# Memory keys, query projection, prompt cross attention and memory values in one block

### Which function is being tuned?

```python
def memory_kv(mem, mem_norm, w_xk, w_xv):
    B, M, _ = mem.shape
    mn = rms_norm(mem, mem_norm)
    return ((mn @ w_xk).reshape(B, M, X_HEADS, X_HEAD_DIM),
            (mn @ w_xv).reshape(B, M, X_HEADS, X_HEAD_DIM))

def cross_attend(hn, mem_k, mem_v, w_xq, w_xo):
    B, T, _ = hn.shape
    q = (hn @ w_xq).reshape(B, T, X_HEADS, X_HEAD_DIM)
    s = jnp.einsum('bthd,bmhd->bhtm', q, mem_k).astype(jnp.float32) * (X_HEAD_DIM ** -0.5)
    p = jax.nn.softmax(s, axis=-1).astype(mem_v.dtype)
    o = jnp.einsum('bhtm,bmhd->bthd', p, mem_v).reshape(B, T, X_HEADS * X_HEAD_DIM)
    return o @ w_xo
```

### Which lines change?

One block in place of two.

The memory block and the cross block become one. TensorE makes the four key parts with the turns between them, the query projection with the key transposes in its middle, the scores, then the four value parts with the transposes of the probabilities between them, and the output products. The value parts are made column half by column half; the output products use the banks 4 to 7 and then 0 to 3. SyncE issues the first expert tile at the block's start, the store of the keys and the four loads of cached keys after the fourth key part, and the store of the values, the load of the cached values and the load of the output weights after the last value part. The key and value weights have a semaphore each. The clearing of the semaphores stands behind the joint block, and the bias loads of the last block wait until the stores have landed.

```diff
-            sp.dma_start(wk, w_xk[0].rearrange("(k p) n -> p k n", p=P)).then_inc(wkv_loaded, 16)
+            sp.dma_start(wk, w_xk[0].rearrange("(k p) n -> p k n", p=P)).then_inc(wk_loaded, 16)
...
-        sp.dma_start(wv, w_xv[0].rearrange("(k p) n -> p k n", p=P)).then_inc(wkv_loaded, 16)
+        sp.dma_start(wv, w_xv[0].rearrange("(k p) n -> p k n", p=P)).then_inc(wv_loaded, 16)
...
-    kv_made, kv_moved, mk_turned = sem("kv_made"), sem("kv_moved"), sem("mk_turned")
-    with nc.Block() as block:
...
-    clear_semaphores()
-
     RING = 12
...
+    kv_made, kv_moved, mk_turned, mkT_ready = sem("kv_made"), sem("kv_moved"), sem("mk_turned"), sem("mkT_ready")
+    PARTS = ((0, 0), (0, 1), (1, 0), (1, 1), (0, 0), (1, 0), (0, 1), (1, 1))
     cx = {n: sem("cross_" + n) for n in ("q_made", "q_moved", "scored", "max", "exp", "probs", "turned", "pt_ready", "out", "out_moved")}
     with nc.Block() as block:
         @block.sync
         def _(sp):
+            fill(sp, 0, 0)
+            sp.wait_ge(kv_moved, 4)
+            store(sp, memk_prompt[0, 0].rearrange("(t p) h n -> p t (h n)", p=P), mk)
+            keys_stored[0] = n_stored[0]
+            for b in range(G):
+                sp.dma_start(Kx[:, b], cache_mem_k[0, b].rearrange("(s p) h n -> p s (h n)", p=P)).then_inc(kx_loaded[b], 16)
+            sp.wait_ge(kv_moved, 8)
+            store(sp, memv_prompt[0, 0].rearrange("(t p) h n -> p t (h n)", p=P), mv)
+            sp.dma_start(Vx, cache_mem_v[0, 0:G].rearrange("b (s p) h n -> p b s (h n)", p=P)).then_inc(vx_loaded, 16)
             sp.dma_start(wxo, w_xo[0].rearrange("(k p) n -> p k n", p=P)).then_inc(wxo_loaded, 16)
-            fill(sp, 0, 0)
 
         @block.tensor
         def _(pe):
+            def memory_part(i):
+                t, n = PARTS[i]
+                w = wk if i < 4 else wv
+                for k in range(KD):
+                    last = pe.matmul(ps[:, i % 4, :], memT[:, k, cols(t)], w[:, k, n * 512:(n + 1) * 512], start=(k == 0), stop=(k == KD - 1))
+                last.then_inc(kv_made, 1)
+
+            def probs_turned(h):
+                pe.wait_ge(cx["probs"], h + 1)
+                for q in range(2):
+                    for s in range(2):
+                        last = pe.transpose(ps[:, 4 + h, s * SEQ + q * P:s * SEQ + (q + 1) * P], scx[:, 2 * h + q, s * P:(s + 1) * P], ident)
+                last.then_inc(cx["turned"], 1)
+
+            pe.wait_ge(wk_loaded, 16)
+            for i in range(4):
+                memory_part(i)
+                if i < NT:
+                    turn(pe, i)
             pe.wait_ge(wxq_loaded, 16)
+            pe.wait_ge(x_emptied, 2 * NT)
             for c in range(KD):
-                if c >= 4:
+                if c < 4:
+                    pe.wait_ge(kv_moved, c + 1)
+                else:
                     pe.wait_ge(cx["q_moved"], c - 3)
                 for k in range(KD):
                     last = pe.matmul(ps[:, c % 4, 0:TOK], wxq[:, k, c * P:(c + 1) * P], xnT[:, k, :], start=(k == 0), stop=(k == KD - 1))
                 last.then_inc(cx["q_made"], 1)
+                if c == 3:
+                    for j in range(4):
+                        for k in range(2):
+                            for t in range(2):
+                                b = 2 * j + k
+                                last = pe.transpose(ps[:, 4 + j, (2 * k + t) * P:(2 * k + t + 1) * P], mk[:, t, b * P:(b + 1) * P], ident)
+                        last.then_inc(mk_turned, 1)
             pe.wait_ge(cx["q_moved"], KD)
             for h in range(H):
+                pe.wait_ge(mkT_ready, h + 1)
                 for q in range(2):
                     for k in range(2):
                         last = pe.matmul(ps[:, 4 + h, q * MEM:(q + 1) * MEM], qxT[:, 2 * h + k, q * P:(q + 1) * P], mkT[:, 2 * h + k, :], start=(k == 0), stop=(k == 1))
                 last.then_inc(cx["scored"], 1)
-            for h in range(H):
-                pe.wait_ge(cx["probs"], h + 1)
-                for q in range(2):
-                    for s in range(2):
-                        last = pe.transpose(ps[:, h, s * SEQ + q * P:s * SEQ + (q + 1) * P], scx[:, 2 * h + q, s * P:(s + 1) * P], ident)
-                last.then_inc(cx["turned"], 1)
+            pe.wait_ge(wv_loaded, 16)
+            memory_part(4)
+            probs_turned(0)
+            probs_turned(1)
+            memory_part(5)
+            probs_turned(2)
+            probs_turned(3)
+            memory_part(6)
+            memory_part(7)
             for k in range(KD):
-                pe.wait_ge(cx["pt_ready"], k // 2 + 1)
-                if k >= 4:
-                    pe.wait_ge(cx["out_moved"], k - 3)
+                pe.wait_ge(cx["pt_ready"], H)
+                pe.wait_ge(kv_moved, 6 if k < 4 else 8)
                 for s in range(2):
-                    last = pe.matmul(ps[:, 4 + k % 4, 0:SEQ], mv[:, s, k * P:(k + 1) * P], pTx[:, k // 2, s, :], start=(s == 0), stop=(s == 1))
+                    last = pe.matmul(ps[:, 4 + k if k < 4 else k - 4, 0:SEQ], mv[:, s, k * P:(k + 1) * P], pTx[:, k // 2, s, :], start=(s == 0), stop=(s == 1))
                 last.then_inc(cx["out"], 1)
 
         @block.scalar
         def _(act):
+            squares(act)
             act.wait_ge(stored, keys_stored[0])
             for c in range(KD):
                 act.wait_ge(cx["q_made"], c + 1)
+                if c == 0:
+                    act.wait_ge(mk_turned, 4)
                 nc.scalar.copy(qxT[:, c, :], ps[:, c % 4, 0:TOK]).then_inc(cx["q_moved"], 1)
             for h in range(H):
                 act.wait_ge(cx["max"], h + 1)
@@ -1741,13 +1727,32 @@
         def _(dve):
             link = lambda ins: dve_chain.link(dve, ins)
 
+            def part_out(i):
+                t, n = PARTS[i]
+                dve.wait_ge(kv_made, i + 1)
+                nc.vector.tensor_copy((mk if i < 4 else mv)[:, t, n * 512:(n + 1) * 512], ps[:, i % 4, :]).then_inc(kv_moved, 1)
+
             def negative_max(h):
                 dve.wait_ge(cx["scored"], h + 1)
                 m = small[:, 30 + 2 * h:32 + 2 * h]
                 link(nc.vector.tensor_reduce(m, ps[:, 4 + h, :].rearrange("p (q n) -> p q n", q=2), AX, ALU.max))
                 nc.vector.tensor_scalar(m, m, -X_SCALE, None, ALU.mult).then_inc(cx["max"], 1)
 
-
+            def probs_out(h):
+                dve.wait_ge(cx["turned"], h + 1)
+                nc.vector.tensor_copy(pTx[:, h, :, :].rearrange("p s n -> p (s n)"), ps[:, 4 + h, :]).then_inc(cx["pt_ready"], 1)
+
+            factors(dve)
+            scale(dve, 0)
+            for i in range(4):
+                if i < NT - 1:
+                    scale(dve, i + 1)
+                part_out(i)
+                if i < NT:
+                    take_out(dve, i)
+            for j in range(4):
+                dve.wait_ge(mk_turned, j + 1)
+                nc.vector.tensor_copy(mkT[:, 2 * j:2 * j + 2, :].rearrange("p k n -> p (k n)"), ps[:, 4 + j, :]).then_inc(mkT_ready, 1)
             negative_max(0)
             for h in range(H):
                 if h + 1 < H:
@@ -1756,14 +1761,22 @@
                 total = small[:, 38 + 2 * h:40 + 2 * h]
                 link(nc.vector.reciprocal(total, total))
                 nc.vector.tensor_tensor(scx[:, 2 * h:2 * h + 2, :], scx[:, 2 * h:2 * h + 2, :], rep(total, [P, 2, MEM]), ALU.mult).then_inc(cx["probs"], 1)
-            for h in range(H):
-                dve.wait_ge(cx["turned"], h + 1)
-                nc.vector.tensor_copy(pTx[:, h, :, :].rearrange("p s n -> p (s n)"), ps[:, h, :]).then_inc(cx["pt_ready"], 1)
+            part_out(4)
+            probs_out(0)
+            probs_out(1)
+            part_out(5)
+            probs_out(2)
+            probs_out(3)
+            part_out(6)
+            part_out(7)
             for k in range(KD):
                 dve.wait_ge(cx["out"], k + 1)
-                nc.vector.tensor_copy(oxT[:, k, 0:SEQ], ps[:, 4 + k % 4, 0:SEQ]).then_inc(cx["out_moved"], 1)
-
-
+                nc.vector.tensor_copy(oxT[:, k, 0:SEQ], ps[:, 4 + k if k < 4 else k - 4, 0:SEQ]).then_inc(cx["out_moved"], 1)
+
+
+    clear_semaphores()
+
+    memory_stored = n_stored[0]
     sx = {n: sem("scross_" + n) for n in ("cleared", "q_ready", "turned", "moved_act", "moved_dve", "scored", "max", "exp", "probs", "p_turned",
                                           "pt_ready", "out", "o_moved_act", "o_moved_dve", "o_turned", "o_done")}
 
...
         @block.sync
         def _(sp):
             fill(sp, 3, 0)
+            sp.wait_ge(stored, memory_stored)
             for i in range(3):
                 sp.dma_start(bias[i * NE:(i + 1) * NE, 0:2 * D], b_e1[0]).then_inc(mo["b_loaded"], 16)
                 sp.dma_start(bias[i * NE:(i + 1) * NE, 2 * D:3 * D], b_e2[0]).then_inc(mo["b_loaded"], 16)
```

(14 more changed lines are left out.)

### What did one profiled run look like?

How to read it: one execution, slowest core, us unless ns; L and a number is a source line. 1 busy time by engine, 2 the same in 40 slices (tenths; PEclk the granted TensorE clock), 3 DMA queues, 4 the chain that set the end, 5 groups by cost and what they waited for, 6 DMA issues and landing times.

```text
span 1543.3 us, 20707 instructions
## 1 busy us (share of the span) xinstructions
PE 1401.6 (91%) x8282; PEld 701.1 (45%) x8282; DVE 465.1 (30%) x1111; ACT 240.6 (16%) x422; POOL 44.5 (3%) x39
## 2 busy tenths in 40 slices
PE   7999899879989898999999899899899899899896
PEld 6767776545447644333333333333333333333332
DVE  1856544462212434131131121122122113212213
ACT  1053223221002244001000001001011001000002
POOL 0000100000000142000000000000000000000000
PEclk9999999869999998999999999999999999999999
DMA  8111534417337764999999999999999999999996
GB/s 355 38 51 56 191 116 159 185 37 260 141 112 297 252 272 163 424 423 428 424 424 428 424 424 427 424 425 427 424 425 426 424 426 426 424 426 425 424 428 250
DMA packets 96705, 490.64 MB, mean 318 GB/s; under 512 B 9299, under 2 KB 14511, under 8 KB 61610
## 3 DMA queue, kind: packets, MB, share of 16 engines
q1 hardware_dynamic: 94074, 468.89, 73.9%
q0 software_dynamic: 2304, 20.97, 3.5%
q10 hardware_dynamic: 280, 0.11, 0.0%
HBM read 484.00 MB, written 6.04 MB: 318 GB/s over the span
## 4 chain that ended last, share of the span: by engine, by line
PE 39%; DMA 16%; DVE 6%; issue 2%; ACT 1%; POOL 1%; SPq 1%; POOLq 0%; DVEq 0%
DMA arena<-in_w_e 16%; PE ps L1941 15%; PE ps L1977 15%; PE ps L1989 4%; PE ps L1964 2%; PE ps L1931 1%; DVE arena L2507 1%; DVE arena L2517 1%; DVE arena L2514 1%; DVE arena L2515 1%; SPq L1684 1%; DMA arena<-in_cache_mem_k 1%; PE ps L2005 1%; PE ps L1993 1%; POOL arena L2316 0%
## 5 line engine op out<-in xcount | busy, mean ns | idle before, releaser
L1941 PE MATMUL ps<-arena 128*64 128x512 f32 x2048 | 454.5, 595 | 18.8 <-DMA arena<-in_w_e 18.2
L1941 PEld LDWEIGHTS ps<-arena 128*64 128x64 f32 x2048 | 145.3, 137 | 300.0 <-issue 298.5
L1977 PE MATMUL ps<-arena 128*64 128x512 f32 x960 | 224.7, 628 | 2.0 <-ACT arena L2191 1.9
L1977 PEld LDWEIGHTS ps<-arena 128*64 128x64 f32 x960 | 78.3, 147 | 146.4 <-issue 133.6
L2514 DVE TENSOR_SCALAR arena<-ps 128x1024 f32<-128x1024 f32 x15 | 18.4, 1224 | 293.0 <-PE ps L1941 293.0
L2526 DVE COPY arena<-ps 128x512 f32<-128x512 f32 x15 | 10.4, 691 | 227.1 <-PE ps L1977 227.1
L2189 ACT ACTIVATE arena<-arena 128x1024 f32<-128x1024 f32 x15 | 15.9, 1058 | 325.0 <-DVE arena L2514 325.0
L2532 DVE TENSOR_TENSOR res<-res,ps 128x512 f32<-128x512 f32 x60 | 41.2, 686 | 81.2 <-PE ps L1989 81.2
L1964 PE MATMUL ps<-cst,arena 128*128 128x128 f32 x120 | 23.4, 359 | 43.7 <-DVE arena L2507 43.7
L1631 PE MATMUL ps<-arena 128*128 128x512 f32 x128 | 57.5, 608 | 2.1 <-PEq L1510 2.1
L1989 PE MATMUL ps<-arena 128*128 128x512 f32 x120 | 55.5, 605 | 0.0
(11 more groups left out here) (550 smaller groups left out, 1575.4 us busy)
## 6 DMA issues: line engine op xcount, KB each, us to landing
arena<-in_w_e SPq DMA_DIRECT2D x384, 1024.0 KB, 18.3
arena<-in_w_in SPq DMA_DIRECT2D x8, 1380.0 KB, 17.6
arena<-in_cache_mem_k SPq DMA_DIRECT2D x8, 1024.0 KB, 9.8
arena<-in_w_out SPq DMA_DIRECT2D x2, 2048.0 KB, 11.0
arena<-in_w_xk SPq DMA_DIRECT2D x1, 4096.0 KB, 15.2
arena<-in_w_xv SPq DMA_DIRECT2D x1, 4096.0 KB, 12.6
arena<-in_w_xq SPq DMA_DIRECT2D x1, 4096.0 KB, 23.3
arena<-in_cache_mem_v SPq DMA_DIRECT2D x1, 4096.0 KB, 22.6
```

The lines of the kernel that those rows point to most:

```text
L1941: last = pe.matmul(ps[64 * x:64 * x + 64, c, :], xe[:, k, 64 * x:64 * x + 64], ring[n % RING][:, c * 512:(c + 1) * 512], start=False, stop ...
L1977: last = pe.matmul(ps[64 * x:64 * x + 64, 4 + c, :], aT[:, k, 64 * x:64 * x + 64], ring[(n + x) % RING][:, j * D + c * 512:j * D + (c + 1) ...
```

### What were the times without the change?

| | |
|---|---|
| time, median of 3 (range) | 1544.94 us (1544.08 to 1545.63) |
| the profiled execution, time and span | 1545.05 us, span 1543.3 us |
| busy: TensorE, VectorE, ScalarE, GpSimd | 91%, 30%, 16%, 3% |
| HBM traffic | 484.00 MB read, 6.04 MB written, mean 318 GB/s |
| chain that ended last, largest shares | TensorE 39%, transfers 16%, VectorE 6% |
| memory block, first key product to the barrier behind it | 390.35 to 457.9 us |
| cross block | 457.9 to 507.9 us |
| first product of the expert loop | 601.89 us |

### What happened to the run time?

The edit cost 0.55% of the run time.

The changed kernel takes 1553.86 us (median of 4 runs, 1550.04 to 1556.35) against 1545.16 us before (4 runs, the three of the table above among them): ratio 1.0055, 95% interval [1.0033, 1.0077]. It is slower by 0.55%. The profiled execution took 1550.04 us, with a span of 1548.2 us.

The account below looks back on a forecast made before the run. It took the arrival of cached keys, not TensorE's work, as the bound: 8 us won before the sampled block are lost waiting for keys, plus about 1.5 to 7.5 us. 1544.9 + 6 = 1551 us, range 1543 to 1555.

Parts of the forecast that it names:

- Eight microseconds won on TensorE: Before the sampled block: with the hole gone, it starts near 500 us instead of 508; query projection about 28.5 us.
- Loads issued near 492 us: SyncE's queue: 9.4 MB wait for the last value part; the fifth sample's keys land between 524 and 530 us.
- Eight microseconds lost again: At the wait for the fifth sample's keys: TensorE waits 12 to 17 us, losing the gain and 1.5 to 7.5 more.
- 1551 us, with 6 us lost: Whole kernel: the end moves as much as the keys, 1544.9 + 6 = 1551 us; chance of slower 0.70.
- the sum's own terms: Whole kernel: eight microseconds won, then lost at the keys with about 1.5 to 7.5 us more; 6 us taken.
- the 9.4 MB, put at 22.4 us: SyncE's queue: store of values, cached values and output weights start near 492, run at 421 GB/s, end near 516.
- What stands behind them: Expert fill, biases and fifth sample's keys behind the 9.4 MB: keys land between 524 (all at 421 GB/s) and 530.
- The way to the other side: At the fifth sample's keys: later loads share the engines with the 9.4 MB, keys come in time, 1537 us; faster 0.16.
- this stretch has no slack: From the keys through scores, bias and router into the expert loop: the end moves by as much as the keys.

### Why was the prediction right?

The main cause: making the memory's values after the scores holds back 8 MB of loads (cached values and output weights) and a 1 MB store until the last value part: they were issued between 450 and 458 us and are now issued from 488 us on. They then stand in SyncE's one queue ahead of the fifth sample's cached keys, for which the sampled tokens' attention soon waits. TensorE waited 17.34 us for these keys instead of 3.16 us. With the two loads issued late in the old kernel, and its two blocks kept, the wait was 17.47 us and the time rose by 12.5 us, to 1558.43 us; with the joint block kept and the values made early, the wait was 1.69 us and the time 1542.71 us, 11 us under the changed kernel.

Point by point:

- Eight microseconds won on TensorE by closing the hole of 6.40 us between the two blocks: right. Counted from the first key product, the sampled block starts 8.4 us sooner. The query projection takes 28.9 us where 28.5 was forecast.
- Loads issued near 492 us, keys between 524 and 530 us, a wait of 12 to 17 us: right, at the upper end. The loads were issued from 487.71 us and the keys' first transpose is at 526.06 us in an execution that runs 3.2 us early at the first key product; set that right, and it is 491 and 529.3 us.
- Eight microseconds lost again and 1.5 to 7.5 us more: right at the keys, which come 6.7 us later than before. The expert loop starts 7.2 us later.
- 1551 us, with 6 us lost: the direction was right, and 1553.86 us lie inside the range of 1543 to 1555. But the measured 8.7 us are more than the 7.5 that the sum's own terms allow; the range was wider than they are. From the first key product to the end of the program the profiled executions differ by 8.1 us. Of that, 6.7 are at the keys, 0.6 between them and the loop, and 0.9 behind the loop's start, which was not traced.
- The term that the sum had too small is the 9.4 MB, put at 22.4 us from their bytes. From the first issue (487.71 us) to the landing of the output weights (514.2 us) they took 26.4 us, and as much in the joint block with the values made early (446.85 to 473.3 us). The sum also has a slip that by luck made up for 1.6 us of this: 492 and 22.4 make 514.4 us, not the 516 that it goes on with.
- What stands behind them, the expert tile, the biases and the keys: forecast between 8 us (516 to 524, everything at 421 GB/s) and 14 us (516 to 530, what it had taken before the change). It took 11.9 us, from 514.2 to 526.0 us. That is over the full rate because the six bias loads (1.2 MB) ran at about 200 GB/s, half the rate of the loads around them. With the biases and one expert tile (2.2 MB) moved behind the keys, the keys came 9.4 us sooner, where full rate would give 5.3.
- What the sum left out: during its idle 17 us TensorE's granted clock falls from 1.00 (510 to 513 us) to 0.50, 1.2 GHz (from 516 us), and the first transposes behind the wait run 1.97 us instead of 1.09. From the keys' arrival to the expert loop the changed kernel takes 79.81 us (605.87 − 526.06) against 79.25 (601.89 − 522.64): 0.6 us.
- The way to the other side, that the keys share the engines with the earlier loads and come in time: it didn't happen. The loads landed in the order of their issue, the keys last, and without the 4.19 MB of cached values the keys came 11.5 us sooner, so what stood ahead was served ahead. The Trainium skill, "DMA: Bandwidth & Descriptors", section "Queues, rings and completion order", says that each engine takes the descriptors of one ring in their order; these runs agree for loads that all came from SyncE.

Nearly all behind the wait moved with it: from the keys to the expert loop the kernel before takes 79.25 us, and the five others 77.9 to 81.4 us. The forecast that this stretch has no slack holds within those 2 us.

### What carries over to other kernels?

When work is moved to close a hole on the busiest engine, follow the buffers it frees: here the value weights and the normed memory were held 40 us longer, and the loads that reuse their space were held with them while the queue stood nearly empty (18 GB/s). Then look at what stands behind those loads in the same queue: the gap closed was 6.4 us, the wait at the keys grew by 14.2 us. Order a queue by when its loads are needed: with the values made early, the joint block took 1542.71 us. And put small loads that are slow for their size behind the ones that something waits for: with the biases and one expert tile behind the refills, the changed kernel took 1545.89 us, 8 us less.

### What did the runs show of the hardware?

- Six bias loads of 128 or 256 KB, each to 32 partitions, kept the transfer engines at a share of 1.00 to 1.02 while moving 194 to 208 GB/s, and 206 GB/s in the kernel without the load of the cached values; loads to 128 partitions ran at 415 to 421 GB/s at the same share. The Trainium skill, "SBUF — State Buffer", section "Door 1: The DMA port swizzle", says that partitions 0 to 31 reach 8 of the 16 ports and gives some 218 GB/s as the limit there; the rate here agrees, though no run here varied the partitions.
- From the first issue to the last landing, 9.4 MB took 26.4 us in the changed kernel, 8.4 MB 24.0 us in the old kernel with late loads, and 5.2 MB 15.4 us without the cached values. At 421 GB/s the bytes alone would be 22.4, 19.9 and 12.5 us: 3 to 4 us came on top each time.
- In the joint block with the values first, TensorE waited 0.91 and 0.53 us between short transposes and 1.74 us behind them, and the output products that followed were granted 0.70 of the clock over 10.2 us, a mixture of its two levels, 1.2 and 2.4 GHz. They took 10.22 us. The kernel before has the same waits of 0.91 and 0.53 us, not the one of 1.74, and a granted clock of 1.00; its output products took 7.17 us. In the changed kernel, where value parts fill these waits, they took 7.07 us. No run changed the wait of 1.74 us alone, so that it makes the difference is not shown.
